# Top-k with gate matrix and expert loop in one block, the last gate transfer split in two, loop buffers laid out anew

## The diff under test

The two blocks become one, without the barrier between them. The first two loads of u are issued at the start of the block. The twelfth transfer of G is cut into the first 8 of the 64 pairs and the other 56; the loads of G for pairs 0 and 1 follow the first part. The copies of the second half of the gathers' indices and gates are issued before the last two transfers of G. Where a loop buffer lies over a buffer of the routing, its first use waits on a semaphore. The offsets of u_raw, v_raw, Gt, ug, vg, xt, accg, u_split and c_split in SBUF are other ones. The loop's arithmetic is as it was. On POOL the first two subtractions of u come ahead of the first gathers.

```diff
-        u_split = split_at("u_split", 0, 4 * D)
-        c_split = split_at("c_split", 4096, 8 * DENSE)
+        u_split = split_at("u_split", 10752, 4 * D)
+        c_split = split_at("c_split", 2048, 8 * DENSE)
...
+            u_raw = arena[:, 21760:23808].rearrange("p (e n) -> p e n", e=2)
+            v_raw = arena[:, 0:2048].rearrange("p (e n) -> p e n", e=2)
+            Gt = arena[:, 19968:19968 + 4 * DENSE].rearrange("p (s g e t) -> p s g e t", s=2, g=NTG, e=2)
+            ug = arena[:, 16896:19968].rearrange("p (s n) -> p s n", s=3)
+            vg = arena[:, 5120:8192].rearrange("p (s n) -> p s n", s=3)
+            xt = arena[:, 14848:16896].rearrange("p (m n) -> p m n", m=2)
+            accg = arena[:, 8192:10240].rearrange("p (m n) -> p m n", m=2)
...
+                G_SAVED = (16 + NTG // 2 * 16, 16 + NTG // 2 * 16 + 16)
+                FIRST_PAIRS = 8
+
+                @block.sync
+                def _(sp):
...
+                    def save_g(g, pairs):
+                        sp.dma_start(gd[:, pairs, g:g + 1].rearrange("p n g e t -> p n (g e t)"),
+                                     stg[:, g % 2].rearrange("p (n e) t -> p n (e t)", e=2)[:, pairs]).then_inc(g_saved[g % 2], 16)
+
+                    for e in range(2):
+                        load_u(0, e)
+                    with sp.Fori(0, NTG // 2 - 1) as it:
+                        for sg in range(2):
+                            sp.wait_ge(g_out, it * (TG // 2) + (sg + 1) * (TG // 4) + 4)
+                            sp.dma_start(gd[:, :, bass.ds(it * 2 + sg, 1)].rearrange("p n g e t -> p n (g e t)"),
+                                         stg[:, sg].rearrange("p (n e) t -> p n (e t)", e=2)).then_inc(g_saved[sg], 16)
+                    half = TOPK * PK_HEADS // 2
+                    sp.wait_ge(b_picks, 1)
+                    sp.dma_start(gidx_b[SAMP:P, 0:half], gidx_b[0:SAMP, half:P]).then_inc(b_halved, 16)
+                    sp.dma_start(ggate_b[SAMP:P, 0:half], ggate_b[0:SAMP, half:P]).then_inc(b_halved, 16)
+                    sp.wait_ge(g_out, (NTG - 1) * (TG // 4) + 4)
+                    save_g(NTG - 2, slice(0, PAIRS))
+                    sp.wait_ge(g_out, NTG * (TG // 4) + 4)
+                    save_g(NTG - 1, slice(0, FIRST_PAIRS))
+                    sp.wait_ge(route_ready, TILES)
+                    sp.dma_start(gain_row, t["ffn_row"][L].broadcast_to([P, D])).then_inc(row_in, 16)
+                    sp.wait_ge(g_saved[0], G_SAVED[0])
+                    sp.wait_ge(g_saved[1], G_SAVED[1] - 16)
+                    for k in range(2):
+                        load_g(k, k)
+                    save_g(NTG - 1, slice(FIRST_PAIRS, PAIRS))
+                    for e in range(2):
+                        load_v(0, e)
+                    sp.wait_ge(xt_b, 1)
+                    sp.dma_start(xt[SAMP:P, 1], xt[0:SAMP, 1]).then_inc(xt_b_in, 16)
+                    loads(1, 1, False)
+                    sp.wait_ge(g_saved[1], G_SAVED[1])
+                    with sp.Fori(0, PAIRS // 2 - 1) as i:
+                        for s in range(2):
+                            loads(i * 2 + (2 + s), s, True)
...
                 @block.scalar
...
+                    def steps(k, s, more):
+
+                        act.wait_ge(g_saved[s], G_SAVED[s])
+                        for e in range(2):
+                            act.wait_ge(h_done, k * 2 + (e + 1))
...
+                    act.wait_ge(route_ready, TILES)
+                    for e in range(2):
+                        u_hi_of(0, e)
+                    act.wait_ge(b_picks, 2)
+                    for e in range(2):
+                        v_hi_of(0, 0, e)
...
                 @block.gpsimd
...
+                    for e in range(2):
+                        u_lo(0, e)
+                    pool.wait_ge(b_picks, 2)
+                    pool.wait_ge(b_halved, 32)
+                    pool.wait_ge(g_done, 2 * OCTS)
+                    for m in range(3):
+                        gather_u(0, m)
+                    pool.wait_ge(g_saved[1], G_SAVED[1])
+                    for m in range(3):
+                        gather_v(0, m)
...
-                @block.sync
-                def _(sp):
-                    with sp.Fori(0, NTG // 2) as it:
...
-                    sp.wait_ge(b_halved, 32)
-                    for sg in range(2):
-                        sp.wait_ge(g_saved[sg], NTG // 2 * 16 + 16)
...
-                    sp.dma_start(gain_row, t["ffn_row"][L].broadcast_to([P, D])).then_inc(row_in, 16)
-                    for e in range(2):
-                        load_u(0, e)
-                    load_g(0, 0)
-                    for e in range(2):
-                        load_v(0, e)
...
-                    for m in range(3):
-                        gather_u(0, m)
-                    for e in range(2):
-                        u_lo(0, e)
-                    for m in range(3):
-                        gather_v(0, m)
```

More of the change, by code:

```diff
@@ new lines, in trunk @@
+            v_raw = arena[:, 0:2048].rearrange("p (e n) -> p e n", e=2)
[4 more added lines that the diff above has]
+            accg = arena[:, 8192:10240].rearrange("p (m n) -> p m n", m=2)
+            gain_row = accg[:, 1]
@@ new lines, in trunk @@
+            hid = beside(1, 4)[:, 0:3]
+            ghid = beside(1, 4)[:, 4:10].rearrange("p (s n) -> p s n", s=2)
+            cg = beside(1, 4)[:, 12:18].rearrange("p (s n) -> p s n", s=2)
+            us = u_split[:, :].rearrange("p (e h n) -> p e h n", e=2, h=2)
+            vs = w_split[:, :].rearrange("p (s e h n) -> p s e h n", s=2, e=2, h=2)
+            cs = c_split[:, :].rearrange("p (s e h t) -> p s e h t", s=2, e=2, h=2)
+            uv = at("pk_u")
+            vv = at("pk_v").rearrange("(p n e) d -> n e p d", p=P, e=2)
@@ new lines, in trunk @@
+            u_rows = t["u_rows"]
+            v_rows = t["pk_v"].rearrange("l e d -> (l e) d")
+            member = (0, 0, 1)
+            with stage(nc, "v_steps", "cand_ready", "shifted", "exp_done", "route_ready", "t_done", "t_out", "onehots_ready", "b_ready",
+                       "g_done", "g_out", "g_saved0", "g_saved1", "b_picks", "b_halved", "row_in", "xt_b", "xt_b_in", "u_in0",
+                       "u_in1", "v_in0", "v_in1", "g_in0", "g_in1", "u_hi", "u_ready", "v_hi", "v_ready", "h_done", "gelu_done",
+                       "p_done", "c_hi", "c_ready", "o_done", "dot_done", "hid_gelu", "cg_ready", "vg_done", "zeroed") as (
+                    block, v_steps, cand_ready, shifted, exp_done, route_ready, t_done, t_out, onehots_ready, b_ready, g_done, g_out,
+                    g_saved0, g_saved1, b_picks, b_halved, row_in, xt_b, xt_b_in, u_in0, u_in1, v_in0, v_in1, g_in0, g_in1, u_hi,
+                    u_ready, v_hi, v_ready, h_done, gelu_done, p_done, c_hi, c_ready, o_done, dot_done, hid_gelu, cg_ready,
+                    vg_done, zeroed):
@@ L1748, in lookup, with load_u, load_v, load_g @@
                     return cands[n % 2 if c == 0 else 2][r].bitcast(U32).rearrange("p h (j a) -> p h j a", a=TOPK)
+                u_in, v_in, g_in = (u_in0, u_in1), (v_in0, v_in1), (g_in0, g_in1)
+                G_SAVED = (16 + NTG // 2 * 16, 16 + NTG // 2 * 16 + 16)
+                FIRST_PAIRS = 8
+                @block.sync
+                def _(sp):
+                    def load_u(k, e):
+                        sp.dma_start(u_raw[:, e], uv[bass.ds(k * 2 + e, 1)].rearrange("o p x -> (o p) x")).then_inc(u_in[e], 16)
+                    def load_v(k, e):
+                        sp.dma_start(v_raw[:, e], vv[bass.ds(k, 1), e].rearrange("o p d -> (o p) d")).then_inc(v_in[e], 16)
+                    def load_g(k, s):
+                        sp.dma_start(Gt[:, s].rearrange("p g e t -> p (g e t)"),
+                                     gd[:, bass.ds(k, 1)].rearrange("p n g e t -> p (n g e t)")).then_inc(g_in[s], 16)
+                    def loads(k, s, later):
+                        for e in range(2):
+                            sp.wait_ge(u_ready, k * 2 + (e - 1))
+                            load_u(k, e)
+                        if later:
+                            sp.wait_ge(p_done, k * 2 - 2)
+                            load_g(k, s)
+                        for e in range(2):
+                            sp.wait_ge(v_ready, k * 2 + (e - 1))
+                            load_v(k, e)
+                    def save_g(g, pairs):
[32 more added lines that the diff above has]
+                            loads(i * 2 + (2 + s), s, True)
@@ L1773, in _, with hidden, output @@
                                         last.then_inc(g_done, 1)
+                    def hidden(k, first=False):
+                        for e in range(2):
+                            pe.wait_ge(u_ready, k * 2 + (e + 1))
+                            if not first:
+                                pe.wait_ge(c_ready, k * 2 + (e - 1))
+                            split_products(pe, ps[:, e, 0:DENSE],
```

(184 more changed lines are left out.)

## The computation

```python
def route_and_mix(xb):
    q = (xb @ wq).reshape(TB, PK_HEADS, 2, PK_HALF)
    s = jnp.einsum('thcd,hcnd->thcn', q, keys).astype(jnp.float32)
    sv, si = lax.top_k(s, PK_TOPK)
    cand = (sv[:, :, 0, :, None] + sv[:, :, 1, None, :]).reshape(TB, PK_HEADS, PK_TOPK * PK_TOPK)
    cidx = (si[:, :, 0, :, None] * PK_NKEYS + si[:, :, 1, None, :]).reshape(TB, PK_HEADS, PK_TOPK * PK_TOPK)
    tv, ti = lax.top_k(cand, PK_TOPK)
    eidx = jnp.take_along_axis(cidx, ti, axis=-1).reshape(TB, PK_HEADS * PK_TOPK)
    gate = jax.nn.softmax(tv, axis=-1).reshape(TB, PK_HEADS * PK_TOPK)
    act = jax.nn.gelu(jnp.einsum('td,tjd->tj', xb, u_tab[eidx]).astype(jnp.float32), approximate=False)
    return jnp.einsum('tj,tjd->td', (gate * act).astype(xb.dtype), v_tab[eidx])
```

## Baseline

| | before |
|---|---|
| median of 3 executions | 4871.96 us (4864.89 to 4874.79) |
| profiled execution, its own time | 4865.23 us |
| its span in the trace | 4863.4 us |
| PE busy in the span | 3863.2 us (79%) |
| DVE busy in the span | 3487.4 us (72%) |
| POOL, ACT busy in the span | 2118.6 us (44%), 1760.5 us (36%) |
| DMA moved | 870.87 MB, mean 179 GB/s |

### Its profile

One profiled execution on the slowest core, in us unless ns is written; L12 is line 12 of the kernel. 1 busy time (PEld: TensorE's weight loads), 2 busy tenths in 40 slices (PEclk: granted clock), 3 DMA queues, 4 the chain that ended last, 5 costly groups with the idle time before them and its releaser, 6 DMA issues. The chain is left out here.

```text
span 4863.4 us, 77764 instructions
## 1 busy us (share of the span) xinstructions
PE 3863.2 (79%) x29074; PEld 3529.4 (73%) x29074; DVE 3487.4 (72%) x5434; ACT 1760.5 (36%) x3508; POOL 2118.6 (44%) x1128
## 2 busy tenths in 40 slices
PE   6967385693579999999979564847844899999998
PEld 5945374683479999999869353837734899999997
DVE  2064644389979999999820646353898899999998
ACT  2231211225834444444321312112267444444443
POOL 2300020221068888888722000202200788888886
PEclk9976685897989999999989666858988999999999
DMA  3211000212599999999821110002035999999997
GB/s 109 70 34 59 1 12 10 81 36 62 126 318 338 343 342 337 343 341 338 295 78 53 60 33 2 12 28 72 27 81 127 344 338 344 341 338 342 340 340 269
DMA packets 474210, 870.87 MB, mean 179 GB/s; under 512 B 223072, under 2 KB 279200, under 8 KB 473088
## 3 DMA queue, kind: packets, MB, share of 16 engines
q1 hardware_dynamic: 363392, 465.13, 28.7%
q0 software_dynamic: 110592, 402.70, 22.6%
HBM read 805.56 MB, written 61.58 MB: 178 GB/s over the span
## 5 line engine op out<-in xcount | busy, mean ns | idle before, releaser
L2098 DVE SCALAR_TENSOR_TENSOR arena<-arena 128x1024 f32<-128x1024 f32 x384 | 1024.8, 2669 | 1.4 <-DMA arena<-u_rows,arena 1.4
L2017 POOL DMA_INDIRECT arena<-u_rows,arena x384 | 620.9, 1617 | 314.4 <-POOLq L130 229.7
L2024 POOL TENSOR_TENSOR u_split<-arena,u_split 128x1024 fp32r<-128x1024 f32 x256 | 685.2, 2677 | 117.0 <-ACT u_split L1971 114.3
L154 PE MATMUL ps<-x_split,u_split 128*128 128x384 f32 x2048 | 689.0, 336 | 55.7 <-POOL u_split L2024 54.1
L156 PE MATMUL ps<-x_split,u_split 128*128 128x384 f32 x2048 | 688.3, 336 | 0.0
L155 PE MATMUL ps<-x_split,u_split 128*128 128x384 f32 x2048 | 687.7, 336 | 0.0
L2068 PE MATMUL ps<-w_split,c_split 128*128 128x512 f32 x1536 | 600.1, 391 | 0.0
L2067 PE MATMUL ps<-w_split,c_split 128*128 128x512 f32 x1536 | 599.8, 391 | 0.0
L2066 PE MATMUL ps<-w_split,c_split 128*128 128x512 f32 x1536 | 597.4, 389 | 0.0
L2020 POOL DMA_INDIRECT arena<-pk_v,arena x384 | 463.6, 1207 | 164.9 <-DVE arena L2106 84.7
L2106 DVE SCALAR_TENSOR_TENSOR arena<-arena 128x1024 f32<-128x1024 f32 x384 | 483.7, 1285 | 8.5 <-DMA arena<-pk_v,arena 8.3
(11 more groups left out here) (366 smaller groups left out, 8338.5 us busy)
## 6 DMA issues: line engine op xcount, KB each, us to landing
arena<-pk_u SPq DMA_DIRECT2D x256, 512.0 KB, 4.5
arena<-pk_v SPq DMA_DIRECT2D x256, 512.0 KB, 6.9
g_scratch<-arena SPq DMA_DIRECT2D x24, 2048.0 KB, 11.3
arena<-g_scratch SPq DMA_DIRECT2D x128, 384.0 KB, 5.2
arena<-w_in SPq DMA_DIRECT2D x28, 1024.0 KB, 5.4
arena<-pk_wq SPq DMA_DIRECT2D x16, 1024.0 KB, 6.4
arena<-cache_k SPq DMA_DIRECT2D x32, 256.0 KB, 2.7
arena<-cache_v SPq DMA_DIRECT2D x32, 256.0 KB, 3.5
```

What stands on the lines that cost most here:

```text
L154: pe.matmul(out, lhi, rhi, start=(n == 0), stop=False)
L2017: pool.indirect_dma_start(ug[:, m], None, u_rows, bass.IndirectOffsetOnAxis(picks(k, m), 0)).then_inc(ug_in[m], 16)
L2024: pool.tensor_tensor(us[:, e, 1], u_raw[:, e], us[:, e, 0].bitcast(F32), ALU.subtract).then_inc(u_ready, 1)
L2098: dve.scalar_tensor_tensor(ug[:, m], ug[:, m], 1.0, xt[:, member[m]], ALU.mult, ALU.mult, accum_out=hid[:, m:m + 1]).then_inc(dot_done, 1)
```

## On the chip

Change in run time: -0.22%.

The median of 20 executions is 4858.11 us (4848.54 to 4872.37), that of 20 of the kernel before 4869.58 us; the ratio is 0.9978, with a 95% interval of 0.9971 to 0.9985. The changed kernel is faster by 0.22%, and its median by 11.5 us. The profiled execution took 4849.55 us (span 4847.7 us) against 4865.23 us. In a second series the same kernel had a ratio of 0.9972 (0.9958 to 0.9985) to the kernel before, and its median was 15.6 us lower.

A forecast was written before the change was run, and what follows sets the result against it. The prediction took PE to bound the loop (850 us busy of 850), so only its start counts: the second pair starts 8 us earlier per layer, and two layers give 16 us, hence 4856 us, range 4842 to 4866.

The forecast's parts named there:

- Only the start of the loop counts: In the loop PE is the bound, 850 us busy of 850; a layer ends earlier by whatever PE's unbroken work starts earlier.
- The first pair near 1344, some 19 us earlier: Start of the loop: after the routing only a cast (1.05 us) and a subtraction (2.97 us at most) precede PE's start.
- The second pair at 1369, 8 us earlier, because v is queued behind the rest of G: Start of the loop: v landed at about 1362, second pair starts at 1369 instead of 1377, setting the steady pace.
- The loads' share in that forecast: After G's short part (1343): G loads, v and u gathers together 10 us, rest of G 8 to 9 us.
- the dropped wait: Before the loop: no engine works for 13.5 us while SP waits for G's last 2 MB; early u loading drops this.
- The sum, 16 us: Second pair 8 us earlier per layer; two layers give 16 us.
- The level, 4856 us: Whole kernel: predicted 4856 us, range 4842 to 4866.
- The way to the other side, crowding by the gathers of v: Gathers of v and rest of G crowd v and u loads; second pair 6 us later per layer, 4884 us.

## Review

### Why the prediction was right, and what its sum left out

The main cause of the gain: the loop's second pair of experts starts earlier against the end of the routing, 31.5 us after the start of the routing's last matmuls instead of 40.2 us, and from there on TensorE works without a break. Its waits at the start of the loop, ahead of the first and of the second pair, fell from 28.2 to 18.5 us in layer 1.

- **Only the start of the loop counts.** Held. In the loop TensorE was busy 850 of 850 us before and after. With the first pair's u loaded only after the routing, the first pair started 7.4 us later, the second 3.7 us, and the loop ended 3.7 us later.
- **The first pair near 1344, some 19 us earlier.** Held: 1345.08 us, 6.2 us after the routing's last matmuls began where it was 25.6 us before. Little of this is kept, since the first pair is done (1356.0) long before the second can start.
- **The second pair at 1369, 8 us earlier, because v is queued behind the rest of G.** Held, with 1370.42 us and a gain of 8.7 us in layer 1 and 8.1 in layer 2. That the order of the loads is the cause was shown: with v of the first and u of the second pair issued ahead of the rest of G, and POOL's gathers of v moved behind the second pair's subtractions, the second pair started 22.2 us after the routing's last matmuls, TensorE's wait ahead of it fell from 14.4 to 5.1 us, and the kernel took 4838.8 us.
- **The loads' share in that forecast.** The total held, its terms did not. From the landing of G's short part (1344.4) to the cast of the second v (1363.53) it was 19.1 us, where 18 to 19 were forecast. But the rest of G, put at 8 to 9 us and at most 10 after a transfer that had the DMA engines to itself, took 15.2 us to land; the gathers of u, issued from 1347.52 us on, ran beside it and not after it.
- **What releases the gain.** The forecast counted the dropped wait and the early u, and gave the split no price of its own. With the last transfer of G whole again the second pair came 37.4 us after the routing's last matmuls, and the ratio to the kernel before was 0.9999 (0.9989 to 1.001): without the split about 6 of the 8.7 us are lost, and no gain in time can be measured. SP, held 8.85 us by the next issue and then by the wait for the landing, issues v 15.8 us after those matmuls instead of 7.0. With u loaded late the loop ended 3.7 and 3.3 us later per layer, which is what the early u is worth. The two parts overlap with the rest of the merge and needn't add up; the merge without both was not run.
- **The sum, 16 us.** The stretch from the routing to the loop's end shrank by 9.3 and 8.1 us. A term was left out: the barrier at the loop's end takes 1.0 us longer in each layer (3.08 against 2.12 us). That makes 15.5 us, and the profiled executions differ by 15.7 us. The medians of 20 executions differ by 11.5 us, those of a second series by 15.6 us. 15.5 us would be a ratio of 0.9968, just outside the first series' interval (0.9971 to 0.9985) and inside the second's (0.9958 to 0.9985). Two profiles of the same changed kernel have the same stretches to 0.2 us while the stages ahead of the routing end 5.5 us apart; whether that variation, or a cost of the merge in the stages ahead, makes the missing 4 us stays open.
- **The level, 4856 us.** That 4858.1 us was measured, only 2.1 us off, is in part luck: the forecast took 16 us off a median of three executions, 4871.96 us, which lay 2.4 us above the median of 20. And the gain of 0.22%, with an interval from 0.15 to 0.29%, lies hardly over the 0.2% for which the forecast had a chance of 0.75.
- **The way to the other side, crowding by the gathers of v.** It did not come: they were issued from 1360.78 us on, when the second v had all but landed (it was cast at 1363.53).

The Trainium skill, "DMA: Bandwidth & Descriptors", section "Queues, rings and completion order", says that on each DMA engine descriptors are consumed in ring order. The trace agrees: the first v, issued from 1345.87 us behind the 1792 KB rest of G, was not cast before 1361.87, and with v issued ahead of that rest the second v was cast 14.0 instead of 24.6 us after the routing's last matmuls. SP itself was held in these issues until 1357.1, and no run tells how much of v's delay is this hold and how much the order of the queue.

### What to carry to other kernels

When two stages are merged, ask which instruction starts the steady pace, and read in each in-order program what stands ahead of its inputs: here TensorE's start 19 us earlier is worth 8.7 us, since its second piece of work is fed late. A large store that nothing needs soon belongs behind the loads that the next stage does need, and so does every wait for that store in the other engines' programs: moving only the store gave a new wait of 16.4 us on POOL and a time 0.1% under the kernel before, within the noise, while moving both gave 0.6%. For changes of some 10 us compare stretches between fixed points of the traces, as whole executions here differ by some 20 us.

### What the runs showed of the hardware

An issue can hold the issuing engine. Behind a 2 MB transfer of G the next issue on SP took 8.90 us in the kernel before and 8.85 us with the last transfer whole again, and behind the 1792 KB rest the two loads of v took 11.24 us to issue, where they took 0.94 us with no such transfer ahead. Moving the rest of G behind the loads didn't remove this hold: it went to the next pair's loads of v (13.57 us), which are wanted later. So what stands next behind a large store decides what the hold costs.

Ending a block costs time for each of its semaphores: POOL's 24 clears took 1.54 us and 39 took 2.51 us, 0.064 us each.

In layer 1 TensorE begins at the lower of its two clocks after each of the long idle stretches at the start of the loop, 4.1 and 14.4 us in the changed kernel, 23.5 and 4.7 us before. Windows of the changed kernel in layer 1:

```profile
core 0: us, PE busy (x) PEld busy (x) DVE busy (x) ACT busy (x) POOL busy (x), PEclk, DMA share, GB/s
1347.00:1349.00 2.00, 2.00 (x8) 2.00 (x7) 2.00 (x2) 0.00 (x0) 1.83 (x2) 0.50 1.00 331
1351.00:1353.00 2.00, 2.00 (x13) 2.00 (x13) 0.88 (x1) 0.00 (x0) 0.92 (x1) 1.00 1.22 276
1353.00:1356.00 3.00, 3.00 (x18) 2.69 (x16) 0.00 (x0) 0.00 (x0) 0.00 (x0) 1.00 0.93 256
...
1360.00:1362.00 2.00, 0.00 (x0) 0.00 (x0) 0.00 (x0) 0.13 (x1) 0.94 (x1) 0.61 1.02 417
1370.40:1372.00 1.60, 1.58 (x5) 1.58 (x6) 1.60 (x4) 0.03 (x1) 1.49 (x1) 0.50 1.02 410
1374.00:1376.00 2.00, 2.00 (x12) 2.00 (x12) 2.00 (x3) 0.18 (x1) 1.84 (x2) 0.98 0.83 256
```

The granted clock is 0.50, that is 1.2 GHz, in the first window shown after either start, and about 1.00, 2.4 GHz, some microseconds on. The kernel before has two slow starts as well, 0.50 in 1362.70:1364.00 and in 1378.00:1380.00. After shorter waits it stayed at 1.00: 2.25 and 1.56 us ahead of the second pair and within it in layer 2 of the kernel before, and 1.0 us in layer 1 with the loads and POOL's gathers reordered. The first pair's 48 products took 10.93 us of PE time, 1.0 us more than before (9.92). This fills part of the wait ahead of the second pair and doesn't move that pair, whose u and v come later. A slow start of the second pair does count: its first products took 10.2 us in the changed kernel, where the clock was at 0.98 in 1374.00:1376.00, 3.6 us after that start and later, and 10.9 us before, where it was still 0.50 in 1380.00:1382.00, until 4.6 us after.

The small pieces of G are slow to move. In the kernel before, with the last transfer of G alone in flight, the DMA engines moved 212 GB/s at a share of 0.93 (1341.00:1350.00), all in packets under 512 B; on the 4 KB rows of the loads and gathers they moved 411 GB/s at 1.03 (1374.00:1376.00). In the changed kernel the two kinds run at once, and the windows of 2 to 3 us from 1345 to 1370.4 lie between 211 and 417 GB/s. The Trainium skill, "DMA: Bandwidth & Descriptors", section "Specifications", gives 512 B as the smallest transfer at line rate; the pieces of G are 256 B (2 x 32 values of 4 B), and the trace agrees in direction.
